# Gathered rows placed by halves, and conv taps on TensorE four shifts at a time from a copy in DRAM

## The edit

Two things change. First, a gather's two halves get places of their own: the same memory is 18 places for halves instead of 9 slots (26 instead of 13, and 32 instead of 16, later on); a gather still writes two neighbouring places, as u v or as v u (the table exists in both orders), a u place is free after its dot product, a v place after the matmuls. `half_plan` picks the places. Second, in the convolution VectorE does 7 taps in every group; `u` is stored to DRAM and read back per block of 128 channels so that the partitions hold 32 channels at four neighbouring shifts, and one matmul with a 128x32 matrix does four taps for 32 channels. VectorE writes those matrices, and ScalarE none. The fetched copies lie in the idle value buffer (streams) or in two slots of the weight ring (prompt), whose next loads come after them. The constants of `walk` change too.

```diff
-DVE_TAPS = (14, 7, 7)
+DVE_TAPS = 7
+SHIFTS = (TAPS - DVE_TAPS) // 4
-COST_CONV = (2.0, 3.0, 3.2)
+COST_CONV = (1.6, 2.2, 2.4)
-FIRST_SLOTS = 9
+U_SLOTS, V_SLOTS = 7, 11
+UV_HALVES, VALUES_HALVES, KEYS_HALVES, RING_HALVES = 18, 4, 4, 2 * W_RING
 # Weave.issue
-        while n < min(GATHERS, TOPK * self.route) and n - self.slots < len(self.freed):
+        while (n < min(GATHERS, TOPK * self.route) and n - self.v_slots < len(self.freed)
+               and n - self.u_slots < len(self.done_at)):
 # half_plan, the choice for a gather
+        ends_at = {"u": m + 1.0, "v": m - q_before(q) % 4 + 9.5}
+                    late = max(free_at[p], free_at[p + 1])
+                    choices.append((late + (edges + abs(free_at[p] - free_at[p + 1])) / 20, p, v_first))
+        _, p, v_first = min(choices)
 # sync engine
+        def turn(g, j):
+            if j >= 2:
+                sp.wait_ge(conv_ps, DT * g + j - 1)
+            elif j == 1 and g != LIVE:
+                sp.wait_ge(blk_ps, block_number(g, MERGE))
+            for k in range(4):
+                o = DVE_TAPS + k
+                ...
+                    src = u_d[j * P:(j + 1) * P, o:o + 256 + TURN]
+                    dst = turned(g, j)[32 * k:32 * k + 32, :, :]
+                sp.dma_start(dst, src.rearrange("(c r) t -> r c t", c=4)).then_inc(u4_in[j % 2], 16)
+            if n is None:
+                ...
+                    turn(LIVE, j)
+            elif n >= BLOCKS and n % BLOCKS == MERGE + 1:
+                sp.wait_ge(u_out, 16 * (n // BLOCKS + 1))
+                for j in range(DT):
+                    turn(n // BLOCKS, j)
+                sp.wait_ge(conv_ps, DT * (n // BLOCKS) + DT - 1)
+            elif n >= BLOCKS and n % BLOCKS == MERGE + 2:
+                sp.wait_ge(conv_ps, DT * (n // BLOCKS + 1))
 # gpsimd, free(m)
+                    elif kind == "u":
+                        pool.wait_ge(dots, i + 1)
+                    else:
+                        pool.wait_ge(v_used, i // 4 + 1)
-            nc.gpsimd.indirect_dma_start(out=uv[SLOT[m]], out_offset=None, in_=exp_uv,
+            nc.gpsimd.indirect_dma_start(out=at_place(PLACE[m], 2 * D), out_offset=None, in_=exp_vu if TURNED[m] else exp_uv,
 # tensor engine, conv
-            for m in range(M * part // TAP_PARTS, M * (part + 1) // TAP_PARTS):
-                pe.wait_ge(diag_made, d + 1)
-                nc.tensor.matmul(conv_sum[:, 0:T], diag[d % DIAGS], src, start=(m == 0), stop=(m == M - 1)).then_inc(diag_used, 1)
+            if part == 0:
+                pe.wait_ge(u4_in[j % 2], 64 * (4 * g + j // 2 + 1))
+                pe.wait_ge(w_made, DT * g + j + 1)
+            for m in range(SHIFTS * part // TAP_PARTS, SHIFTS * (part + 1) // TAP_PARTS):
+                for c in range(4):
+                    last = nc.tensor.matmul(conv_sum[32 * c:32 * c + 32, 0:T], w_shift[j % 2][:, c, m, :], rows_of, start=(m == 0), stop=(m == SHIFTS - 1))
 # scalar engine: the diagonals are gone
-                nc.scalar.activation(diag[d % DIAGS], ident, ACT.Copy, scale=w_dw[:, j, k:k + 1]).then_inc(diag_made, 1)
 # vector engine
+        def by_channel_and_shift(g, j):
+            nc.vector.tensor_tensor(w_shift[j % 2].rearrange("p c m r -> p (c m) r"), cols[:, None, C_I32:C_I32 + 32].to_broadcast([P, 4 * SHIFTS, 32]),
+                                    by_shift[:, j, :, None].to_broadcast([P, 4 * SHIFTS, 32]), ALU.mult).then_inc(w_made, 1)
```

More of the change, by code:

```diff
@@ L71 @@
 C_I32, C_DW = 54, 86
-COLS = C_DW + DT * TAPS
+C_SHIFTS = C_DW + DT * DVE_TAPS
+COLS = C_SHIFTS + DT * 4 * SHIFTS
 R_LAM, R_IOTA, R_GFFN = 0, 4 * DH, 4 * DH + TOPK
@@ L77 @@
 U_S = HIST + NEW
+TURN = 4 * (SHIFTS - 1)
+WIDTH_S = (STREAMS - 1) * U_S + TURN + NEW
 def block_number(g, b):
@@ L130, in restart @@
         self.n = 0
[L133 to L138, removed]
 def taps_before(g):
-    return sum(DT * DVE_TAPS[k] for k in range(g))
+    return DT * DVE_TAPS * g
 class Weave:
@@ L166, in issue @@
         n = len(self.landed)
-        while n < min(GATHERS, TOPK * self.route) and n - self.slots < len(self.freed):
+        while (n < min(GATHERS, TOPK * self.route) and n - self.v_slots < len(self.freed)
+               and n - self.u_slots < len(self.done_at)):
             self.asks = max(self.asks + ASK_US, self.idx_at[n // TOPK])
-            if n >= self.slots:
-                self.asks = max(self.asks, self.freed[n - self.slots])
+            if n >= self.v_slots:
+                self.asks = max(self.asks, self.freed[n - self.v_slots])
+            if n >= self.u_slots:
+                self.asks = max(self.asks, self.done_at[n - self.u_slots])
             self.bus = max(self.bus, self.asks + LANDING_US) + US_PER_MB
@@ L309, in walk @@
         if g == LATE:
-            weave.slots += 4
+            weave.u_slots += 4
+            weave.v_slots += 4
         if mark:
@@ L360, in walk @@
         if g == LATE:
-            weave.slots += 3
+            weave.u_slots += 3
+            weave.v_slots += 3
         if mark:
@@ L382, with half_plan @@
 ITEMS = GATHERS + TILES
-FIRST_SLOTS = 9
-def slot_plan():
+U_SLOTS, V_SLOTS = 7, 11
+UV_HALVES, VALUES_HALVES, KEYS_HALVES, RING_HALVES = 18, 4, 4, 2 * W_RING
+def half_plan():
     marks = {}
@@ L390, in slot_plan @@
     walk(skip, skip, skip, mark=lambda name, i: marks.__setitem__(name, i))
[L391 to L394, removed]
-    for m in range(ITEMS):
[L396 to L414, removed]
+    opened = [0] * UV_HALVES + [item_of(marks["attended", LATE] + 12)] * (VALUES_HALVES + KEYS_HALVES)
+    opened += [item_of(marks["routed", LATE] + 12)] * RING_HALVES
+    ends = [0, UV_HALVES, UV_HALVES + VALUES_HALVES, UV_HALVES + VALUES_HALVES + KEYS_HALVES, len(opened)]
@@ new lines, in half_plan @@
+    region = [sum(p >= e for e in ends) for p in range(len(opened))]
+    q_before = lambda q: q - (q > H_AT)
+    free_at, held = [0.0] * len(opened), [None] * len(opened)
+    place, turned, before = [], [], []
+    for m in range(ITEMS):
+        live = [p for p in range(len(opened)) if m >= opened[p]]
+        tile, q = divmod(m, PER_TILE + 1)
+        if q == H_AT:
+            p = min(live, key=lambda p: free_at[p])
+            place.append(p)
+            turned.append(False)
+            before.append([held[p]])
+            held[p], free_at[p] = ("h", m), m + 16.0
+            continue
+        ends_at = {"u": m + 1.0, "v": m - q_before(q) % 4 + 9.5}
+        choices = []
+        for p in live:
+            if p + 1 in live and region[p] == region[p + 1]:
+                for v_first in (False, True):
+                    kinds = "vu" if v_first else "uv"
+                    edges = 0.0
+                    for side, kind in ((p - 1, kinds[0]), (p + 2, kinds[1])):
+                        if side in live and region[side] == region[p]:
+                            edges += min(abs(free_at[side] - ends_at[kind]), 8.0)
+                    late = max(free_at[p], free_at[p + 1])
+                    choices.append((late + (edges + abs(free_at[p] - free_at[p + 1])) / 20, p, v_first))
+        _, p, v_first = min(choices)
+        place.append(p)
+        turned.append(v_first)
+        before.append([held[p], held[p + 1]])
+        for side, kind in zip((p, p + 1), "vu" if v_first else "uv"):
+            held[side], free_at[side] = (kind, m), ends_at[kind]
@@ L415, in encoder, with landed_in_place @@
+    return place, turned, before, len(opened)
+PLACE, TURNED, BEFORE, PLACES = half_plan()
+def landed_in_place(m):
+    return 16 * sum(PLACE[k] == PLACE[m] for k in range(m + 1))
+def encoder(nc, ctx, x, xT, wts, keys_d, cols_d, rows_d, consts_d, caches, hist, exp_uv, exp_vu,
             y_p, y_s, k_p, v_p, c_p, k_s, v_s, c_s):
@@ L434, in encoder @@
     hx = nc.dram_tensor("hx", (TOK, 2 * D), F32).ap()
+    u_d = nc.dram_tensor("u_d", (DT * P, U_T), F32).ap()
+    us_d = nc.dram_tensor("us_d", (DT * P, STREAMS * U_S), F32).ap()
     scs = nc.dram_tensor("scs", (PH, P, TILES, 2 * NKEYS), F32).ap()
@@ L454, in encoder, with at_place, u_half, v_half @@
     keys = u_r[:, 0:2048].rearrange("p (h k) -> p h k", h=PH)
-    uv = [r[:, s * 2048:(s + 1) * 2048] for r, n in ((uv_r, FIRST_SLOTS), (v_r, 2), (kT_r, 2), (w_r, W_RING)) for s in range(n)]
+    home = [(r, p * D) for r, n in ((uv_r, UV_HALVES), (v_r, VALUES_HALVES), (kT_r, KEYS_HALVES), (w_r, RING_HALVES)) for p in range(n)]
+    def at_place(p, n):
+        r, o = home[p]
+        return r[:, o:o + n]
+    def u_half(m):
+        return at_place(PLACE[m] + (1 if TURNED[m] else 0), D)
+    def v_half(m):
+        return at_place(PLACE[m] + (0 if TURNED[m] else 1), D)
     ck = [w_r[:, s * 2048:s * 2048 + 1024].rearrange("p (h t) -> p h t", h=HEADS) for s in range(W_RING)]
@@ L485, in encoder @@
     gffn = work[:, 0:D]
-    diag = [x[:, P * n:P * (n + 1)] for x in (sq_r, rz_r) for n in range(DIAGS // 2)]
+    w_shift = [x[:, 0:4 * SHIFTS * 32].rearrange("p (c m r) -> p c m r", c=4, m=SHIFTS) for x in (sq_r, rz_r)]
```

(104 more changed lines are left out.)

19 lines of the change are left out of this document (11 added, 8 removed).

## The program it belongs to

```python
C = swish(layer_norm(causal_depthwise_conv(GLU(c), w_dw)))   # 1024 channels, 31 taps
h = x + (sigmoid(g_a) * attention + sigmoid(g_c) * (C @ w_conv_out)) @ w_out
# PEER, for every token: 8 heads x 16 chosen experts of 16384
idx = ...                                # from product keys, 128 per token
u = expert_u[idx]                        # 128 rows of 1024
act = gelu(einsum('thkd,td->thk', u, xt))
y = h + einsum('thk,thkd->td', g * act, expert_v[idx])   # 128 more rows of 1024
```

## The kernel as it stood

| what | us |
|---|---|
| median of three runs (lowest to highest) | 2612.31 (2609.85 to 2618.79) |
| the profiled execution, its own time | 2611.04 |
| its span in the profile | 2608.6 |
| TensorE busy / VectorE busy / ScalarE busy | 1781.6 / 1458.6 / 686.6 |
| ScalarE writing diagonals (L1255, 264 and 256 of them, 0.392 each) | 87.5 + 81.6 |
| VectorE dot product of one gather (L1586), mean of one | 1.22 |
| TensorE, v halves from slots in `uv` (L917, 1896 matmuls of 128x512, four side by side) | 444.7 |
| VectorE, one streams tap (L1364, 128x128), seven in a row | 2.67 |
| VectorE, weights of four gathers (L1563, 128x128) | 0.29 |
| landing of a gather / of a 1 MB weight block, median | 19.0 / 8.8 |
| data moved by DMA over the span | 882.75 MB, mean 338 GB/s |

### Profiler output for the unedited kernel

How to read it: one execution, slowest core, us unless ns; L and a number is a source line. 1 busy time by engine, 2 the same in 40 slices (tenths; PEclk the granted TensorE clock), 3 DMA queues, 4 the chain that set the end, 5 groups by cost and what they waited for, 6 DMA issues and landing times.

```text
span 2608.6 us, 29977 instructions
## 1 busy us (share of the span) xinstructions
PE 1781.6 (68%) x10772; PEld 1219.8 (47%) x10772; DVE 1458.6 (56%) x4013; ACT 686.6 (26%) x1584; POOL 718.6 (28%) x649
## 2 busy tenths in 40 slices
PE   8999769989799788996777777785323333233333
PEld 8889647766477575774554555553000000000000
DVE  1551154477643225546767645556756777577764
ACT  2551122466432112335653311111100110001000
POOL 0000112222222002222223322334434444344441
PEclk9989879999899899998988888897556666666665
DMA  8537879975689668996657999999999999999996
GB/s 283 200 114 252 309 273 395 362 293 210 267 339 395 273 239 317 406 363 263 236 218 296 405 369 420 421 421 421 421 364 421 421 421 420 373 420 421 421 420 252
DMA packets 134851, 882.75 MB, mean 338 GB/s; under 512 B 16688, under 2 KB 23216, under 8 KB 32304
## 3 DMA queue, kind: packets, MB, share of 16 engines
q0 software_dynamic: 92880, 673.75, 64.4%
q1 hardware_dynamic: 24448, 171.37, 17.4%
q10 hardware_dynamic: 17376, 35.72, 4.0%
HBM read 860.80 MB, written 19.98 MB: 338 GB/s over the span
## 4 chain that ended last, share of the span: by engine, by line
PE 46%; DMA 36%; issue 7%; DVE 5%; POOL 3%; ACT 2%; ACTq 1%; SPq 0%; DVEq 0%; POOLq 0%
PE psum L641 20%; DMA uv<-in_exp_uv,idx 16%; DMA kT<-in_exp_uv,idx 10%; PE psum L937 8%; PE psum L917 8%; DMA v<-in_exp_uv,idx 5%; PE psum L655 3%; DMA w<-in_exp_uv,idx 2%; POOL uv L615 2%; DMA xs<-hx 1%; PE psum L777 1%; PE psum L795 1%; DVE uv L1586 1%; POOL v L615 1%; PE psum L692 1%
## 5 line engine op out<-in xcount | busy, mean ns | idle before, releaser
L615 POOL DMA_INDIRECT uv<-in_exp_uv,idx x474 | 522.2, 1102 | 1609.4 <-PE psum L917 1073.3
L1586 DVE CUSTOM_DVE_ANT_0 uv<-uv,xs 128x1024 f32<-128x1024 f32 x474 | 575.6, 1222 | 452.4 <-DMA uv<-in_exp_uv,idx 402.9
L917 PE MATMUL psum<-uv,wst 128*32 128x512 f32 x1896 | 444.7, 801 | 375.8 <-DVE wst L1563 344.7
L641 PE MATMUL psum<-xn,w 128*128 128x256 f32 (+1 forms) x3072 | 587.7, 351 | 7.9 <-DVE xn L1297 5.1
L641 PEld LDWEIGHTS psum<-xn,w 128*128 128x128 f32 x3072 | 512.8, 195 | 89.7 <-issue 33.7
L917 PEld LDWEIGHTS psum<-uv,wst 128*32 128x32 f32 x1896 | 78.2, 132 | 570.4 <-DVE wst L1563 405.5
L1235 ACT ACTIVATE small<-small 128x4 f32<-128x4 f32 x160 | 32.9, 205 | 981.8 <-DVE small L1586 981.0
L917 PE MATMUL psum<-v,wst 128*32 128x512 f32 x220 | 127.1, 947 | 76.2 <-DVE wst L1563 76.2
L917 PE MATMUL psum<-kT,wst 128*32 128x512 f32 x224 | 118.2, 939 | 70.5 <-DVE wst L1563 53.2
L917 PE MATMUL psum<-w,wst 128*32 128x512 f32 x220 | 103.0, 1040 | 79.7 <-DVE wst L1563 79.7
L960 ACT ACT_TABLE_LOAD x114 | 146.3, 1283 | 3.9 <-issue 1.8
(11 more groups left out here) (178 smaller groups left out, 2414.5 us busy)
## 6 DMA issues: line engine op xcount, KB each, us to landing
w<-in_wts SPq DMA_DIRECT2D x144, 1024.0 KB, 8.8
xs<-hx ACTq DMA_DIRECT2D x80, 128.0 KB, 13.7
w<-in_caches SPq DMA_DIRECT2D x8, 1024.0 KB, 4.9
uv<-in_exp_uv,idx POOLq DMA_INDIRECT x474, 19.0
srch<-scs ACTq DMA_DIRECT2D x40, 128.0 KB
scs<-work ACTq DMA_DIRECT2D x16, 256.0 KB, 7.5
u<-in_keys SPq DMA_DIRECT2D x3, 1024.0 KB, 5.8
hx<-y ACTq DMA_DIRECT2D x5, 512.0 KB, 6.8
```

Source lines behind the costliest of these rows:

```text
L615: nc.gpsimd.indirect_dma_start(out=uv[SLOT[m]], out_offset=None, in_=exp_uv, in_offset=bass.IndirectOffsetOnAxis(ap=idx[k % IDX_RING][:, 4 ...
L641: last = nc.tensor.matmul(bank(n)[:, part * T:(part + 1) * T], wslot[position(n) % W_RING][:, k, part * P:(part + 1) * P], rows_of[:, k, : ...
L917: last = nc.tensor.matmul(psum[32 * j:32 * j + 32, s, :], wst[k % 2][:, j, :], uv[SLOT[item_of(4 * k + j)]][:, D + s * 512:D + (s + 1) * 512],
L1586: nc.vector.tensor_tensor_reduce(row, row, xs[:, j, :], 1.0, 0.0, ALU.mult, ALU.add, a_dot[k % 2][:, j:j + 1]).then_inc(dots, 1)
```

## Measured

Run time went up by 2.1%.

The kernel after takes 2665.12 us (median of four, 2662.78 to 2675.96) against 2611.23 us (2609.85 to 2618.79) before: 1.0208 times as long, 95% interval 1.0173 to 1.0244. The prediction was 2557 us with a range of 2505 to 2608.

What follows compares the result with a forecast made beforehand. The prediction took the last 828 us as bound by DMA (share 0.98, 399 GB/s). Its terms, 17 + 22 + 30 - 14 = 55 us saved, gave 2557 us, range 2505 to 2608.

Steps and rivals of the forecast that it cites:

- the end moves only if more bytes are moved earlier: Whole kernel: with the last 828 us DMA-bound, only earlier bytes or a shorter front where DMA is not full help.
- places for u freed at the dot product bring 5% more throughput: Gathers between 525 and 1390 us: u places freed at the dot product give 5% more throughput, 30 us.
- the streams stage falls from 95 to 78 us: First attention stage, streams: 95 us falls to 78; it hides no gathers, so 17 us come through whole.
- The tap matmuls there were priced at 11 us: Streams attention on TensorE: four 32-column matmuls side by side cut tap matmuls from 33.8 to about 11 us.
- the prompt's attention stages take 130 and 185 us: Second and third groups' attention: 155 and 220 us fall to 130 and 185; 22 us of 60 count.
- 11.4 MB more are half free and cost 14 us: Prompt groups' new copies: 11.4 MB, 28 us at 399 GB/s, about half in idle time, so minus 14 us.
- The way to a slower time that was named: Prompt stages: u fetches queue behind gathers, stages stay 155 and 220 us, places bring nothing; about 2640 us, slower chance 0.12.

## Review

### Why the prediction was wrong

The main cause of the outcome, 54 us slower where 55 us faster was forecast, is the order in which front and gathers alternate, and of it the part in the second group. The change gives the cost model of that order more slots (7 for u halves and 11 for v halves, where it had 9 for both together), and with the 11 the model draws gathers forward: 127 instead of 77 of the 128 gathers that exist then lie ahead of the end of the second group's attention. With the whole change but the old order the kernel took 2605.72 us, not 2665.12; with the new order in the second group alone 2676.40, in the third group alone 2595.03.

How the order costs, from the traces: up to the third group's norm the work is fixed, since no more than 128 gathers can be made before the second group's expert scores. Before, they were spread over it. After, 127 were done by 801 us; the DMA engines had run at 358 to 378 GB/s and the front, whose parts every engine executes in one sequence with the gathers, went at the gathers' pace. Then GpSimd waited 238.4 us for new indices and for 168 us the DMA engines carried 137 GB/s, while TensorE was busy 154 of 168 us with weights' matmuls. One stretch bound by DMA and one bound by TensorE in a row take longer than both mixed. 50 gathers in gates and projections add 42 us to them (210 us at a DMA share of 0.89, for 168 at 0.40), since DMA has room there; drawn forward they add about 108 us (430 us for 322, at shares of 0.95 and 0.97). In the third group gathers hardly ran out (besides the wait for the first indices, 343 us, and the 238 us, 52 us of waits for indices are left in the whole span), and what the front lost there the shorter tail gave back. With the old convolution and the new order they ran out in the third group too (137.4 us of waiting for indices), and that kernel was 63 us slower than before.

Point by point:

- That the end moves only if more bytes are moved earlier, or if the front takes less time where the DMA engines are not full. This was right, and it is also the measure of the miss: drawing gathers forward did not move more bytes earlier by the end of the second group's segment, it only moved them within it.
- That places for u freed at the dot product bring 5% more throughput between 525 and 1390 us, 30 us of the 55. This is the step that failed. It took the order of the program as given and let only the buffers change, though the diff changes that order's constants too. Under the old order the places bring nothing: 2605.72 us with them and 2599.86 us without, both with the new convolution. With the old convolution, places and new order together cost 63 us. (The mean traffic of that stretch is 291 GB/s and not the 285 written, which moves the term by less than 1 us.)
- That the streams stage falls from 95 to 78 us and its 17 us come through whole. Wrong in sign, and next in weight. The 95 us were a window that reached into the next stage; between first logits and last tap sum the kernel before took 76 us (91.2 to 167.4) and the convolution alone 104. The tap matmuls there were priced at 11 us and took 22.8, for 36.2 before; the rest of TensorE's work took 62 us for 37, and its idle time grew from 3 to 19 us. The granted clock fell from 0.98 to 0.55, that is mostly to the lower of its two levels, and TensorE waited 22.6 us for cache blocks, which now stand behind the copies in one queue and land in 7.3 us for 4.9. I priced the matmuls that go, not the clock that goes with them. The Trainium skill, TensorE: Matmul & The Clock Gate, Part 1, says that the clock is set by how busy the array has been; the trace agrees, as 72 added matmuls per block brought it back to 0.87. The stage stayed at 104 us with them, so how much of its loss is clock and how much late caches is open.
- That the prompt's attention stages take 130 and 185 us. Near for the convolution alone, 139 and 180 us for 151 and 216 between the same marks. In the kernel after they are 206 and 307 us, because it places 63 and 90 gathers in them for 32 and 44.
- That 11.4 MB more are half free and cost 14 us. The copies for the prompt are 11.4 MB, but the streams' copies, 7.4 MB more, were left out: the convolution moves 18.7 MB more in all (901.49 for 882.75), 45 us if it all came at the 421 GB/s of full stretches. No run separates what these bytes cost. By the stages of the convolution alone, the prompt's attentions gained 12 and 36 us; of that 8 went before the streams' attention, 28 in it and 9 between the third group's norm and its attention, and the tail took 821 us for 822. By the medians 10 us were left.
- The way to a slower time that was named, that fetches of u queue behind gathers, is not what happened: TensorE waited 22.1 us for them in all, and the convolution alone is not slower.

### What to carry to other kernels

Where two kinds of work share one fixed sequence, work that exists in a limited supply was here better spread over the stretches that leave its resource free than done as early as buffers allow; look for the point at which it runs out, and count it, before more buffers are given to the scheduler's model. When a diff changes numbers that a generator turns into an order, print or count that order before pricing anything else. The Trainium skill, Perfetto Trace Analysis, Optimization Strategy, says that performance may be improved by interleaving regimes whose most-contended engines differ; here that interleaving was worth 59 us, the difference between 2665.12 and 2605.72 us.

### What the runs showed of the hardware

- Taking work from TensorE took its clock too: with the tap matmuls at 32 columns the granted clock fell from 0.98 to 0.55 in the streams stage and from 0.93 to 0.74 in the second group's attention, where the busy time fell from 129 of 151 to 73 of 139 us. One 128x16 matmul of the streams attention (`L841` after, `L750` before) took 0.59 us after and 0.37 to 0.38 before. 72 added matmuls per block brought the clock of the streams stage back from 0.55 to 0.87.
- The DMA share does not tell the bandwidth: in the second group's attention the kernel after moved 358 GB/s at a share of 0.95, where the kernel before had 394 at 0.99 and 421 at 1.02 in later stretches. The copies of u, in rows of 1.1 KB, are not the main reason: with the old convolution, which has none, the same stage moved 352 GB/s at 0.91.
